# Attention on one core: the value products of the tile two back move ahead of the first two projection steps

## The chip, the cores and the metric

The kernel runs on one core of a Trainium2 chip. The metric is the device time of one execution in microseconds; where several executions were timed, it is their median. Engine names are those of the profile: PE (TensorE matmul), PEld (its weight loads), DVE (VectorE), ACT (ScalarE), POOL (GpSimd), SP (the queue that issues most DMAs).

## What is computed

One layer of a hybrid streaming encoder over 1024 prompt rows and 32 sample rows: a gated DeltaNet mixer, a chunk-band softmax attention, a merge of the two, and a mixture of experts. The change touches the attention alone:

```python
qb, kb, vb = [t.reshape(Bn, T, HB, DHB) for t in jnp.split(qkv_b, 3, axis=-1)]
# band attention: own chunk of 64 rows and the 8 before it, 8 heads of 64
s = jnp.einsum('bnqhd,bnkhd->bnhqk', qc, kb).astype(jnp.float32) * (Dh ** -0.5) + bias[None, None]
s = jnp.where(valid[None, :, None, None, :], s, -jnp.inf)
p = jax.nn.softmax(s, axis=-1).astype(v.dtype)
o = jnp.einsum('bnhqk,bnkhd->bnqhd', p, vb)
```

The 32 sample rows attend to a cache of 512 rows and to themselves.

## The kernel before

`phase_attention` works through 4 pairs of heads (`p`, `PAIRS` = 4), and for each pair through 9 tiles of 128 query rows (`TILES` = 9; the last one holds the 32 sample rows). Tile `t` sees up to `KT` = 5 tiles of keys, so tiles 0 to 3 are narrower (128, 256, 384, 512 keys) and tiles 4 to 7 have 640; the sample tile has 544.

Each engine runs its own hand-written order, and counters (semaphores) tie them together. On PE the loop index `i` runs from 0 to `TILES + 1`, and in round `i` these pieces come:

- `scores(p, i)` (L1668): query times keys into the PSUM tensors `sc0`, `sc1`, one for each head of the pair. It waits for `x_ready`, by which DVE has read the scores before.
- `turn_v(p + 1, i - NJ)` (L1646) in rounds 3, 4 and 5, while a next pair exists: three transposes of the next pair's values into the PSUM tensor `psy`. ACT copies them out to `v` (`take_v`, L1558, or L1560 and L1561 in round 5) and counts `vt_taken`.
- `step(n)`: n steps of the generator `fill`. For pairs 0 to 2 it is `products(p + 1)`, the projection of the next pair's queries, keys and values. A step is one k of 8 of an output block: three matmuls of 352 columns (`split_matmul`, L145 to L147, high and low parts) into the PSUM tensor `pja`. A block is 8 steps, that is one round; ACT copies it out (`take`, L1548) and counts `pj_taken`, for which the next block's first step waits. The 9 blocks fill rounds 0 to 8; rounds 9 and 10 find the generator empty. In pair 3 `fill` is another product (`modulation`, L1714), and the counts of steps differ.
- `values(p, i - 2)` (L1697) from round 2: the softmax weights of the tile two back, turned, times the values, also into `psy`, columns 0 to 127. It waits for `pt_taken` (ACT has copied that tile's turned weights to `pt`, L1578), for `y_taken` (DVE has copied the output before out of `psy`, L1799) and for `vt_taken` (ACT has copied the values that `turn_v` of the same round left in `psy`).
- `turn(p, i - 1, e)` (L1678) for the two heads e: the transposes of the softmax weights of the tile before into `pst`, each followed by ACT's copy.

DVE adds the bias to the scores and takes the row maximum, ACT takes the exponential, DVE scales by the reciprocal of the sum. `FILL` = 2. ACT's order in a round is `take_v`, two exponentials, two copies of `pst`, then `take` and, every third round in pairs 0 and 1, `high` (L1535), a copy of a whole weight tile for a later pair.

Of the kernel before, what the change touches and what calls it, by code (L numbers as in the profile page):

```python
# [1357 lines left out]
def phase_attention(nc, c):  # L1358
# [7 lines left out]
    FILL = 2  # L1366
    with ExitStack() as ctx:
# [35 lines left out]
        STEPS = {1: 2, 2: 1, 3: 2, 4: 1, 5: 2, 6: 1, 7: 2, 8: 1, 9: 2, 10: 2}  # L1403
# [15 lines left out]
        def tile(p, t):  # L1419
            return TILES * p + t + 1  # L1420
# [9 lines left out]
        with nc.Block() as block:  # L1430
# [186 lines left out]
            def _(pe):  # L1617
# [15 lines left out]
                def products(p):  # L1633
                    for o in range(3):
                        for j in range(NJ):
                            yield from product(p, o, j, pj)

                def turn_v(p, j):

                    if j == 0 and p > 0:  # L1640
                        pe.wait_ge(s["pj_taken"], job(p, 0, NJ - 1))
                    if j > 0:
                        pe.wait_ge(s["vt_taken"], NJ * p + j)
                    for t in range(NJ * j, NJ * j + NJ):
                        r = rows_of(t)
                        tr = pe.transpose(psy[0:r, (t - NJ * j) * P:(t - NJ * j + 1) * P],  # L1646
                                          vT[:, t * P:t * P + r], c.consts[:, C_ID, :])
                    tr.then_inc(s["vt_ready"], 1)

                def scores(p, t):  # L1650
                    if t == 0 and p == 0:
                        pe.wait_ge(s["qz"], 1)
                    elif t == 0:
                        pe.wait_ge(s["pj_taken"], job(p, 2, NJ - 1))
                    if t > 0 or p > 0:
                        pe.wait_ge(s["x_ready"], unit(p, t, 0) - 1)
                    first, n, nk = keys(t)
                    if t == TILES - 1:
                        pe.wait_ge(s["k_in"], 16 * p + 16)
                    cuts = [(0, min(nk, BAND))] + ([(BAND, nk)] if nk > BAND else [])  # L1660
                    for a, b in cuts:
                        for e in range(2):
                            lo, hi = e * DHB, e * DHB + DHB
                            if t < TILES - 1:
                                rhs = kT[p % 2][lo:hi, first * P + a:first * P + b]
                            else:
                                rhs = kc[lo:hi, :] if a == 0 else kT[p % 2][lo:hi, PR:ROWS]
                            mm = pe.matmul(sc[e][:, a:b], qT[p % 2][lo:hi, t * P:(t + 1) * P], rhs, start=True, stop=True)  # L1668
                    mm.then_inc(s["sc_ready"], 1)

                def turn(p, t, e):
                    n = keys(t)[1]
                    pe.wait_ge(s["p_norm"], unit(p, t, e))
                    if unit(p, t, e) > 1:
                        pe.wait_ge(s["pt_taken"], unit(p, t, e) - 1)
                    for k in range(n):
                        m = SR if t == TILES - 1 and k == n - 1 else P
                        tr = pe.transpose(pst[0:m, k * P:(k + 1) * P], pr[tile(p, t) % 2][e][:, k * P:k * P + m], c.consts[:, C_ID, :])  # L1678
                    tr.then_inc(s["pt_ready"], 1)

                def values(p, t, vjobs):
                    first, n, _ = keys(t)
                    pe.wait_ge(s["pt_taken"], unit(p, t, 1))
                    if t > 0 or p > 0:
                        pe.wait_ge(s["y_taken"], tile(p, t) - 1)
                    pe.wait_ge(s["vt_taken"], vjobs)
                    if t == TILES - 1:
                        pe.wait_ge(s["v_in"], 16 * p + 16)
                    for k in range(n):
                        m = SR if t == TILES - 1 and k == n - 1 else P  # L1690
                        for e in range(2):
                            cols = slice(e * DHB, e * DHB + DHB)
                            if t < TILES - 1:
                                lhsT = v[p % 2][:, first + k, cols]
                            else:
                                lhsT = vc[:, k, cols] if k < n - 1 else v[p % 2][0:SR, TILES - 1, cols]
                            mm = pe.matmul(psy[cols, 0:P], lhsT, pt[e][0:m, k * P:(k + 1) * P],  # L1697
                                           start=(k == 0), stop=(k == n - 1))
                    mm.then_inc(s["y_ready"], 1)
# [3 lines left out]
                def modulation():  # L1703

                    pe.wait_ge(s["pj_taken"], job(PAIRS - 1, 2, NJ - 1))
                    for i in range(MSTEPS):
                        k = i % KD
                        for half in range(2):
                            n = 2 * i + half
                            pe.wait_ge(wm_in[n % RM], 16 * (n // RM + 1))  # L1710
                        if i == KD:
                            pe.wait_ge(s["m_taken"], 2)
                        for j in range(4):
                            mm = pe.matmul(pj[32 * j:32 * j + 32, :], c.sc[:, k, :],  # L1714
                                           ring[(2 * i + j // 2) % RM][:, j % 2 * 512:j % 2 * 512 + 512], start=(k == 0), stop=(k == KD - 1))
                        mm.then_inc(s["m_step"], 1)
                        yield
# [15 lines left out]
                def gate_steps(count):  # L1733
                    for _ in range(count):
                        next(gate, None)

                for p in range(PAIRS):
                    fill = products(p + 1) if p + 1 < PAIRS else modulation()

                    def step(n):  # L1740
                        for _ in range(n):
                            next(fill, None)

                    for i in range(TILES + 2):
                        if i < TILES:
                            scores(p, i)
                        vjob = p + 1 < PAIRS and NJ <= i < 2 * NJ
                        if vjob:
                            pe.wait_ge(s["y_taken"], tile(p, i - 3))
                            turn_v(p + 1, i - NJ)  # L1750
                        last = p == PAIRS - 1
                        step(0 if last else FILL)
                        if i >= 2:
                            values(p, i - 2, NJ * (p + 1) + (i - NJ + 1 if vjob else NJ if p + 1 < PAIRS and i >= 2 * NJ else 0))
                        step(min(1, STEPS.get(i, 0)) if last else FILL)
                        if last and i >= TILES:
                            gate_steps(1)
                        if 1 <= i <= TILES:
                            turn(p, i - 1, 0)
                        step(max(0, STEPS.get(i, 0) - 1) if last else FILL)  # L1760
                        if last and i == TILES:
                            gate_steps(2)
                        if 1 <= i <= TILES:
                            turn(p, i - 1, 1)
                        step(0 if last else FILL)
                        if last and i == TILES:
                            gate_steps(2)
# [1291 lines left out]
```

## Time and profile before

| | |
|---|---|
| median of 3 runs | 1803.95 us (1801.12 to 1804.87) |
| the profiled execution, its own time | 1802.99 us |
| its span, first to last instruction | 1800.8 us |
| mean granted PE clock | 0.971 |
| PE busy | 1669.3 us, 93% |
| attention, pairs 0, 1, 2 | 753 to 959 us of the span |
| attention, pair 3 | 959 to about 1029 us |

The span is what the trace covers; the execution's own time is 2.2 us longer. In the rows a line of a timeline gives the start, the duration, the engine, the source line, the tile written and the tiles read, the shape and the count of merged instructions; in square brackets stands how long the engine was idle before it and what released it. Matmuls overlap in the pipeline, so the time that one takes from the queue is the distance from its start to the next start, and not its duration.

### The profile page before, as it was taken

How to read it: one execution, taken by the hardware profiler on the slowest of the kernel's cores; microseconds unless marked ns; L12 is line 12 of the kernel's file. 1: busy time of each engine (PE TensorE's matmuls, PEld its weight loads, DVE VectorE, ACT ScalarE, POOL GpSimd, SP SyncE). 2: the span in 40 equal slices, each digit the busy share in tenths (PEclk: the TensorE clock that was granted, in tenths of full speed). 3: DMA queues.
4: the chain of work that ended last, by engine and by line, in shares of the span. 5: the costliest groups of instructions: out<-in, count | busy, mean ns of one | idle time of the engine just before them, and what ended most of it. 6: DMA issues, size and time to landing. Idle time of an engine off the chain costs nothing. (4 is left out here: it accounts for less than half of the span.)

```text
span 1800.8 us, 31640 instructions
## 1 busy us (share of the span) xinstructions
PE 1669.3 (93%) x11989; PEld 1435.4 (80%) x11990; DVE 1061.0 (59%) x2222; ACT 758.1 (42%) x1472; POOL 160.9 (9%) x142
## 2 busy tenths in 40 slices
PE   4799999999999999999998999998998988999990
PEld 2598999999999999887884699998996865666650
DVE  7557857668685774454445311115339976777766
ACT  2555565555556564354444322222103114444434
POOL 0110000000000000100000000000000004444440
PEclk8799999999999999999999999999999989999995
DMA  9511021120202111302126422114123358988866
GB/s 341 183 64 52 25 79 40 52 69 23 79 25 79 40 54 40 129 13 87 53 82 236 162 77 88 41 36 130 37 107 135 141 198 324 316 280 285 246 181 216
DMA packets 69062, 218.08 MB, mean 121 GB/s; under 512 B 9412, under 2 KB 15324, under 8 KB 64324
## 3 DMA queue, kind: packets, MB, share of 16 engines
q1 hardware_dynamic: 61444, 189.02, 29.5%
q0 software_dynamic: 7488, 27.27, 6.2%
q8 instruction: 90, 1.47, 0.3%
q14 instruction: 40, 0.33, 0.1%
HBM read 176.40 MB, written 42.48 MB: 122 GB/s over the span
## 5 line engine op out<-in xcount | busy, mean ns | idle before, releaser
L145 PE MATMUL bk<-hT_high,w_high 128*128 128x352 f32 x840 | 294.7, 351 | 1.1 <-DVE ssq L1316 1.1
L147 PE MATMUL bk<-hT_high,w_low 128*128 128x352 f32 x840 | 271.9, 324 | 0.0
L146 PE MATMUL bk<-hT_low,w_high 128*128 128x352 f32 x840 | 271.4, 323 | 0.0
L145 PEld LDWEIGHTS bk<-hT_high,w_high 128*128 128x128 f32 x840 | 159.5, 190 | 5.3 <-DVE ssq L1316 1.2
L146 PEld LDWEIGHTS bk<-hT_low,w_high 128*128 128x128 f32 x840 | 159.9, 190 | 0.0
L147 PEld LDWEIGHTS bk<-hT_high,w_low 128*128 128x128 f32 x840 | 158.8, 189 | 0.0
L1097 DVE SCALAR_TENSOR_TENSOR f<-raw,cw,f 128x1059 f32<-128x1059 f32 x72 | 97.1, 1349 | 76.7 <-ACT UV L772 66.9
L145 PE MATMUL pg<-hT_high,w_high 128*128 128x352 f32 x360 | 116.2, 323 | 0.8 <-PEq L1430 0.8
L146 PE MATMUL pg<-hT_low,w_high 128*128 128x352 f32 x360 | 115.4, 321 | 0.0
L147 PE MATMUL pg<-hT_high,w_low 128*128 128x352 f32 x360 | 115.3, 320 | 0.0
L2747 PE MATMUL psD<-wdn,aTx 128*128 x192 | 87.0, 596 | 2.3 <-DVE ob L2879 1.6
L2861 DVE TENSOR_TENSOR ws_low<-wgu,ws_high 128x1024 fp32r<-128x1024 f32 x72 | 83.8, 1219 | 5.7 <-ACT ws_high L2789 4.9
L2789 ACT ACTIVATE ws_high<-wgu 128x1024 fp32r x72 | 70.9, 1048 | 37.5 <-issue 29.3
L1569 ACT ACTIVATE pr<-sx,num 128x640 f32<-128x640 f32 (+5 forms) x72 | 50.6, 702 | 55.5 <-DVE num L1785 52.9
L1998 DVE TENSOR_TENSOR w_low<-wraw,w_high 128x512 fp32r<-128x512 f32 (+1 forms) x30 | 17.4, 618 | 90.6 <-ACT w_high L1977 87.1
L2380 POOL TENSOR_TENSOR payload<-hit,share 128x648 f32<-128x648 f32 x1 | 1.9, 1922 | 747.2 <-DVE hit L2492 747.2
L145 PEld LDWEIGHTS pg<-hT_high,w_high 128*128 128x128 f32 x360 | 67.6, 188 | 1.1 <-issue 1.1
L1998 DVE TENSOR_TENSOR w_low<-wx,w_high 128x512 fp32r<-128x512 f32 (+1 forms) x30 | 17.4, 618 | 85.4 <-ACT w_high L1977 85.4
L146 PEld LDWEIGHTS pg<-hT_low,w_high 128*128 128x128 f32 x360 | 67.6, 188 | 0.0
L147 PEld LDWEIGHTS pg<-hT_high,w_low 128*128 128x128 f32 x360 | 67.5, 187 | 0.0
L145 PE MATMUL psU<-ws_high,xs_high 128*128 128x512 f32 x144 | 63.3, 440 | 3.1 <-DVE xs_low L2852 3.1
L145 PE MATMUL pu<-hT_high,w_high 128*128 128x352 f32 x192 | 62.8, 327 | 2.8 <-DVE w_low L1998 1.9
(486 smaller groups left out, 4086.3 us busy)
## 6 DMA issues: line engine op xcount, KB each, us to landing
wgu<-in_w_gu SPq DMA_DIRECT2D x16, 2048.0 KB, 8.7
wraw<-in_w_gdn SPq DMA_DIRECT2D x32, 512.0 KB, 3.6
wdn<-in_w_dn SPq DMA_DIRECT2D x16, 1024.0 KB, 13.2
wm<-in_w_mod SPq DMA_DIRECT2D x8, 1024.0 KB, 13.3
tmp_x<-x SPq DMA_DIRECT2D x16, 512.0 KB, 3.0
spare<-in_w_mod SPq DMA_DIRECT2D x15, 512.0 KB, 7.7
Dm<-tmp_g_rows SPq DMA_DIRECT2D x8, 576.0 KB, 5.2
EG<-tmp_g_rows SPq DMA_DIRECT2D x8, 576.0 KB, 6.2
```

The costliest lines, as they stand in the source:

```text
L145: pe.matmul(out, lh, rh, start=start, stop=False)
L146: pe.matmul(out, lh, rl, start=False, stop=False)
L147: return pe.matmul(out, ll, rh, start=False, stop=stop)
L1097: ins = dve.scalar_tensor_tensor(out=f[b][:, 0:CONVW], in0=raw[b][:, k:k + CONVW], scalar=cw[:, a, b, k:k + 1], in1=f[b][:, 0:CONVW], op0= ...
L1569: act.activation(pr[tile(p, t) % 2][e][:, 0:nk], x[e][:, 0:nk], ACT.Exp, scale=SCALE, bias=num[:, e, 1:2], accum_out=num[:, e, 2:3]).then_ ...
L1998: dve.tensor_tensor(lo[:, half(j, h), :], raw[j % 2][:, half(j, h), :], plain(hi[:, half(j, h), :]), ALU.subtract).then_inc(w_split, 1)
L2380: pool.tensor_tensor(payload[:, :, :, 1, :], hit[:, :, :, :], share[:, :, :].unsqueeze(3).to_broadcast(wide4), ALU.mult).then_inc(shares, 1)
L2747: mm = pe.matmul(psD[:, h * 512:(h + 1) * 512], aT[b][:, i, :], c.wdn[:, bass.ds(place, 1), i, h * 512:(h + 1) * 512].rearrange("p a c -> ...
L2789: act.activation(flat2(ws[b][0][:, PIECE * i:PIECE * (i + 1), :]), raw(place, i), ACT.Copy).then_inc(w_high, 1)
L2861: x = dve.tensor_tensor(flat2(low[:, part, :]), raw(place, i), plain(flat2(high[:, part, :])), ALU.subtract)
```

## The change

In each round of pairs 0 to 2 PE had: scores, (`turn_v`), two steps, values, two steps, turn, two steps, turn, two steps. Now the first two steps stand behind the values, joined to the two that were there already. Nothing else moves, and no instruction is added or removed. In pair 3 the first count was 0 and stays away, so its order is as before.

```diff
                         last = p == PAIRS - 1
-                        step(0 if last else FILL)
                         if i >= 2:
                             values(p, i - 2, NJ * (p + 1) + (i - NJ + 1 if vjob else NJ if p + 1 < PAIRS and i >= 2 * NJ else 0))
-                        step(min(1, STEPS.get(i, 0)) if last else FILL)
+                        step(min(1, STEPS.get(i, 0)) if last else 2 * FILL)
```

The first place is PE in round 3 of pair 0, one of the nine rounds with a `turn_v` (rounds 3, 4, 5 of three pairs). `sc` are the scores of tile 3, `psy<-consts,raw` is `turn_v`, `pja` are the matmuls of the steps, `psy<-pt,v` are the values of tile 1. Before:

```order
L1668 MATMUL sc<-raw 128x512 x2
L1646 MATMUL psy<-consts,raw 128x128 x3
L145 MATMUL pja<-hT_high,w_high 128x352
L146 MATMUL pja<-hT_low,w_high 128x352
L147 MATMUL pja<-hT_high,w_low 128x352
L145 MATMUL pja<-hT_high,w_high 128x352
L146 MATMUL pja<-hT_low,w_high 128x352
L147 MATMUL pja<-hT_high,w_low 128x352
L1697 MATMUL psy<-pt,v 64x128 x4
```

And in the changed kernel:

```order
L1668 MATMUL sc<-raw 128x512 x2
L1646 MATMUL psy<-consts,raw 128x128 x3
L1697 MATMUL psy<-pt,v 64x128 x4
L145 MATMUL pja<-hT_high,w_high 128x352
L146 MATMUL pja<-hT_low,w_high 128x352
L147 MATMUL pja<-hT_high,w_low 128x352
L145 MATMUL pja<-hT_high,w_high 128x352
L146 MATMUL pja<-hT_low,w_high 128x352
L147 MATMUL pja<-hT_high,w_low 128x352
```

The six matmuls that stood between `turn_v` and the values now stand behind the values, where six more follow.

The second place is PE in round 6 of pair 0, one of the twelve rounds with values and without `turn_v` (rounds 2, 6, 7, 8 of three pairs), as a piece of the difference:

```order
 L1668 MATMUL sc<-raw 128x128 x2
-L145 MATMUL pja<-hT_high,wa_high 128x352
-L146 MATMUL pja<-hT_low,wa_high 128x352
-L147 MATMUL pja<-hT_high,wa_low 128x352
-L145 MATMUL pja<-hT_high,wa_high 128x352
-L146 MATMUL pja<-hT_low,wa_high 128x352
-L147 MATMUL pja<-hT_high,wa_low 128x352
 L1697 MATMUL psy<-pt,v 64x128 x10
```

The values of the tile two back follow the scores at once. On DVE, ACT, POOL and SP the order is the same in both kernels.

## Rows read from the trace of the kernel before

**Rows 1.** The page: busy time and share of the span of PE.
```profile
PE 1669.3 (93%) x11989; PEld 1435.4 (80%) x11990; DVE 1061.0 (59%) x2222; ACT 758.1 (42%) x1472; POOL 160.9 (9%) x142
```

**Rows 2.** Windows, attention pairs 0 and 2: busy time (count) by engine, PEclk, DMA.
```profile
750.00:822.00 72.00, 67.96 (x498) 55.85 (x500) 36.14 (x130) 38.04 (x80) 0.00 (x0) 0.98 0.21 71
...
892.00:959.00 67.00, 65.24 (x492) 53.91 (x488) 29.44 (x122) 30.61 (x69) 0.00 (x0) 1.00 0.26 90
```

**Rows 3.** Timeline of PE, round 6 of pair 2, without `turn_v`.
```profile
929.23 1.35 PE L1668 MATMUL sc<-raw 64*128 64x512 f32 x8
930.51 0.43 PE L145 MATMUL pja<-hT_high,wa_high 128*128 128x352 f32 x1
930.77 0.32 PE L146 MATMUL pja<-hT_low,wa_high 128*128 128x352 f32 x1
...
931.42 0.32 PE L147 MATMUL pja<-hT_high,wa_low 128*128 128x352 f32 x1
931.67 1.31 PE L1697 MATMUL psy<-pt,v 128*64 128x128 f32 x20
```

**Rows 4.** Timeline of PE, round 0 of pair 2: second and 23rd matmul of eight joined steps.
```profile
892.32 0.32 PE L146 MATMUL pja<-hT_low,w_high 128*128 128x352 f32 x1
...
895.66 0.32 PE L146 MATMUL pja<-hT_low,w_high 128*128 128x352 f32 x1
```

**Rows 5.** Timeline of PE, round 3 of pair 0 and round 5 of pair 2: `turn_v`, values.
```profile
770.17 0.55 PE L1646 MATMUL psy<-consts,raw 128*128 128x128 f32 x3
771.61 0.66 PE L1697 MATMUL psy<-pt,v 128*64 128x128 f32 x8
...
922.47 0.55 PE L1646 MATMUL psy<-consts,raw 128*128 128x128 f32 x3
923.91 1.09 PE L1697 MATMUL psy<-pt,v 128*64 128x128 f32 x16
```

**Rows 6.** Timeline of ACT in the same two rounds, and in round 5 of pair 2.
```profile
769.58 1.05 ACT L1535 ACTIVATE w_high<-wraw 128x1024 fp32r<-128x1024 f32 x1
770.75 0.49 ACT L1558 ACTIVATE v<-psy 128x384 f32<-128x384 f32 x1
...
923.23 0.36 ACT L1561 ACTIVATE v<-psy 128x256 f32<-128x256 f32 x1
...
928.38 0.70 ACT L1578 ACTIVATE pt<-pst 128x640 f32<-128x640 f32 x1 [0.92 <-PE pst L1678]
```

**Rows 7.** Timeline of all engines at the phase's start: `turn_v`, its copy, the next `turn_v`.
```profile
751.24 0.55 PE L1646 MATMUL psy<-consts,raw 128*128 128x128 f32 x3 [0.58 <-ACT v L1558]
...
751.82 0.49 ACT L1558 ACTIVATE v<-psy 128x384 f32<-128x384 f32 x1 [0.64 <-PE psy L1646]
...
752.36 0.55 PE L1646 MATMUL psy<-consts,raw 128*128 128x128 f32 x3 [0.58 <-ACT v L1558]
```

**Rows 8.** Timeline of DVE, the end of round 5 of pair 2.
```profile
926.42 0.28 DVE L1799 COPY yb<-psy 128x128 f32<-128x128 f32 x1
```

**Rows 9.** Timeline of PE, round 5 of pair 3: scores, values, with nothing between.
```profile
989.83 1.35 PE L1668 MATMUL sc<-kT,qT 64*128 64x512 f32 x8
991.11 1.31 PE L1697 MATMUL psy<-pt,v 128*64 128x128 f32 x20
```

**Rows 10.** Timeline of PE, last values of a pair, second scores of the next, twice.
```profile
819.84 1.98 PE L1697 MATMUL psy<-pt,vc 128*64 128x128 f32 x16 [0.83 <-ACT pt L1581]
...
828.71 0.70 PE L1668 MATMUL sc<-kT,qT 64*128 64x256 f32 x4
...
890.24 1.09 PE L1697 MATMUL psy<-pt,vc 128*64 128x128 f32 x16 [0.83 <-ACT pt L1581]
...
896.07 0.70 PE L1668 MATMUL sc<-raw 64*128 64x256 f32 x4
```

**Rows 11.** Windows of these two places, columns as in rows 2.
```profile
819.50:823.00 3.50, 3.16 (x24) 2.37 (x24) 0.52 (x3) 0.29 (x1) 0.00 (x0) 0.54 0.00 0
...
890.00:893.50 3.50, 3.26 (x33) 2.80 (x34) 1.44 (x7) 0.19 (x1) 0.00 (x0) 1.00 0.18 59
```

**Rows 12.** Timeline of PEld, round 6 of pair 2.
```profile
930.77 0.19 PEld L147 LDWEIGHTS pja<-hT_high,wa_low 128*128 128x128 f32 x1
```

**Rows 13.** Timeline of PE, pair 3: a turn, with its wait, between other work.
```profile
983.34 0.63 PE L1678 MATMUL pst<-consts,pr 128*128 128x128 f32 x4 [1.42 <-ACT pt L1578]
```

## The prediction

> **What bounds the kernel now.** I began with the page: PE is busy for 93% of the span [rows 1]. Next came the windows, one for each pair of heads. In pairs 0 and 2 PE is busy for 67.96 of 72 us and for 65.24 of 67 us, while DVE and ACT are busy about half of that time [rows 2]. The timeline of PE inside a pair shows the same thing finer: scores, steps, values, turns follow one another without idle time, except in rounds 9 and 10, where no steps are left. So in pairs 0 to 2 PE's queue sets the pace. Every microsecond that PE gains or loses in a round arrives at the end, because pair 3 starts from PE's last values, each later phase starts from the one before, and nothing I found in the trace after the attention waits for something that was started before it.
>
> **What the change moves.** The instructions are the same ones. Two steps (six matmuls of 352 columns) stood in each round between scores or `turn_v` and the values. They served two ends there. They gave ACT time to clear `psy`, and they cost two changes of operand instead of one. Rounds 0, 1, 9, 10 of pairs 0 to 2 and all of pair 3 stay as they are: either there are no values, or no steps. What is left is 3 x 4 = 12 rounds without `turn_v` and 3 x 3 = 9 rounds with it.
>
> **The price of six matmuls in a joined run.** From the second to the 23rd matmul of a run of eight steps 21 spacings take 895.66 - 892.32 = 3.34 us [rows 4], which is 0.159 us each and 0.954 us for six. That is what the six cost behind the values, where they only lengthen a run.
>
> **The twelve rounds without `turn_v`.** Before, from scores to values pass 931.67 - 929.23 = 2.44 us [rows 3]. In pair 3 no steps stand between them, and there the same pieces of the same width take 991.11 - 989.83 = 1.28 us [rows 9]. After the change a round has 1.28 + 0.954 = 2.234 us for what took 2.44 us, a gain of 0.206 us. It comes from the run's start and end: the first projection matmul after other work holds the queue for 0.26 us instead of 0.16 (930.51 to 930.77), and from the last one to the values pass 0.25 us (931.42 to 931.67) [rows 3]. Twelve rounds: -2.47 us.
>
> Do the values find what they wait for? In the widest round ACT's copy of the turned weights ends at 928.38 + 0.70 = 929.08 [rows 6], and the values could now start at 929.23 + 1.28 = 930.51 [rows 3, 9]: 1.4 us to spare. DVE's copy out of `psy` ends at 926.70 [rows 8], 3.8 us ahead. Both are hidden behind the last two steps of the round before and the scores. If the scores' cover were gone, the weights' copy alone would not hold the values up (929.08 is before 929.23).
>
> **The nine rounds with `turn_v`.** Here a wait becomes bare. `turn_v` leaves the next pair's values in `psy`, the product writes into the same `psy`, so ACT has to copy first. What this takes is seen at the phase's start, where `turn_v` follows `turn_v` with nothing between: the copy starts 0.58 us after `turn_v` (751.24 to 751.82), lasts 0.49, and the next PE start comes 0.05 us later, at 752.36 [rows 7]. That is 1.12 us from start to start. In the rounds themselves the copy starts 0.58 us after `turn_v` too (770.17 to 770.75) [rows 5, 6]. Round 3 of pairs 0 and 1 is the one in which ACT has a long copy of weights ahead of it, and that one ends at 769.58 + 1.05 = 770.63, just before it is wanted [rows 6]. I take 0.58 + 0.49 + 0.06 = 1.13 us for rounds 3 and 4. In round 5 the copy is two instructions and ends at 923.23 + 0.36 = 923.59, so the values can start at 923.65, 1.18 us after `turn_v` at 922.47 [rows 5, 6].
>
> Before, from `turn_v` to the values pass 771.61 - 770.17 = 1.44 us, and the same in round 5 [rows 5]. After: 1.13 + 0.954 - 1.44 = +0.644 us in six rounds, 1.18 + 0.954 - 1.44 = +0.694 us in three: 3.86 + 2.08 = +5.94 us. Nothing fills the hole: behind the waiting values in PE's queue stand the four steps, which need nothing from ACT, and they have to wait with them. ACT and DVE have slack in these rounds, so no one else is held up by 0.65 us.
>
> Perfetto Trace Analysis of the Trainium skill, section Optimizing Tensor Performance, speaks against this order: independent groups of matmuls should rotate through different PSUM banks, so that the clearing of one runs under the next group. Here two groups in one tensor become neighbours, and by that rule each of the nine should show the clearing in full; the nine before showed none of it. It gives no figure of its own, and rows 7 show the pattern that it warns of.
>
> **The sum.** 5.94 - 2.47 = +3.5 us. On the profiled execution's own time that is 1802.99 + 3.5 = 1806.5 us. This execution lies 0.96 us under the median of the three runs, and on the median it would be 1803.95 + 3.5 = 1807.4 us. I give 1807.0, between the two: slower by 0.19%. A change of 0.2% (3.6 us) is about what a measurement of this kernel can tell from none, and the sum sits right under it.
>
> **Bounds.** The stall cannot be less than that of rows 7 less what `turn_v` itself takes from the queue, since the values cannot start ahead of the copy; a gain in its place is excluded by that. At most a wait costs what a wait for a copy costs in pair 3, 1.42 us idle [rows 13]; nine of those in place of about 0.83 would be +5.3 us more, but the copy there is wider and comes behind other work of ACT. The gain of a joined run lies between 0 and the 0.206 us worked out.
>
> **Rivals.**
> *Joining saves nothing* (0.12). If a run of projection matmuls has to load its weights in the open each time, the place of a run makes no difference, and only the nine stalls stay. Each is 1.13 or 1.18 us less the 0.30 that `turn_v` takes from the queue when no one waits (1.44 less the six matmuls at 0.159 and the 0.19 of the run's two ends): 6 x 0.83 + 3 x 0.88 = 7.6 us, 1802.99 + 7.6 = 1810.6. For it: each LDWEIGHTS lasts 0.19 us, longer than a spacing. Against it: that load starts at 930.77 together with the matmul ahead of it and costs no time of its own in the run [rows 3, 12]. TensorE: Matmul & The Clock Gate of the Trainium skill, Part 3, says that LDWEIGHTS overlaps running matmuls only when the row group differs. By that rule this rival would hold; in this trace the loads overlap in the same rows of the array, so the trace disagrees.
>
> *The clock hides it* (0.16). This is the case that ends not slower. At the end of pair 0 PE waits twice for ACT, and the granted clock falls to 0.54; at the end of pair 2 the same waits leave it at 1.00 [rows 11]. From the last values of the pair to the second scores of the next pass 828.71 - 819.84 = 8.87 us and 896.07 - 890.24 = 5.83 us [rows 10]: one fall costs 3.0 us. Three pairs end alike and one of them had it. If the moved work puts all three ends at the full level (2.4 GHz, against 1.2 GHz in the fall), the time is 1806.5 - 3.0 = 1803.5. With it the sum is still +0.5 us; it turns to faster once the nine stalls come to less than 0.77 us each instead of 0.83. The opposite, a second fall, gives 1809.5; I keep both as the width of the main case.
>
> *The stalls pull the clock down* (0.08). Nine holes of 0.83 us lie among transposes and half-width matmuls. If each pair's three rounds brought one fall at 3.0 us, the time would be 1806.5 + 9 = 1815.5. Against it: pair 3 has a hole of 1.42 us among just such work [rows 13], and the clock did not fall there.
>
> *As worked out* (0.64). That the change does nothing is no case: the order of PE's queue is different in 21 rounds.
>
> **How the numbers follow.** The main case lies at 1806.5 to 1807.4, so it splits at the bound of 3.6 us: 0.40 within 0.2%, 0.24 slower. The clock's case gives 0.12 within and 0.04 faster (its sum is +0.5 us; runs before spread by 3.7 us). The two others are slower. Faster 0.04, same 0.40 + 0.12 = 0.52, slower 0.24 + 0.12 + 0.08 = 0.44. The range goes from 1803.0 (no fall, a little under 1803.5) to 1811.0 (no gain from joining, 1810.6). Outside are the falls in the stalls, 0.08, and about 0.08 of the clock's case.
>
> **What the profile after would show.** The values of rounds 3, 4, 5 in pairs 0 to 2 would stand with about 0.5 to 0.6 us idle before them (the profile counts from the end of `turn_v`, 0.55 us long), released by ACT's L1558 or L1561, nine times, 1.13 to 1.18 us after `turn_v`. In the other twelve rounds 1.28 us (1.20 in round 8, 0.84 in round 2) from scores to values and no wait. Round 6 of pair 2, from scores to the next scores, would be 0.2 us shorter than before, rounds 3 to 5 0.65 us longer. The span of pair 1 or 2 without a fall would grow by 3 x 0.66 - 4 x 0.206 = 1.2 us. The prediction is wrong if the values in the nine rounds start later than 1.2 us after `turn_v`, if values in the twelve rounds wait for ACT, if a wait appears in pair 3 that was not there, or if the granted clock falls in the middle of a pair.

## The result

| | kernel before | changed kernel |
|---|---|---|
| median | 1801.66 us (20 executions, 1798.28 to 1804.97) | 1807.07 us (20 executions, 1801.80 to 1816.45) |
| ratio to before | | 1.0029, 95% interval 1.0017 to 1.0041 |
| profiled execution, own time | 1802.99 us | 1802.85 us |
| its span | 1800.8 us | 1800.6 us |

The changed kernel is slower by 0.29%. The predicted 1807.0 us is met nearly to the tenth, but that is luck: the median of the kernel before, 1803.95 us over its first three executions, came down to 1801.66 us over twenty, and the difference came out larger than forecast by about as much. The forecast of a difference was +3.5 us, the ratio says +5.2 us (3.1 to 7.4). The likeliest class of the forecast was a change within 0.2%. The measured 0.29% lies above that bound and is clear of zero, though its interval reaches down to 0.17%.

The two profiled executions are no measure of the difference: they took the same time. The one of before had the clock fall at the end of pair 0 [rows 10, 11], which cost it 3.0 us; the one after had no fall in pairs 0 to 2. The other 1.5 us of the +4.5 us read below lie outside the attention: its first scores start at 752.84 us before and at 751.84 us after, and the phases behind it took about 0.5 us less. So I read differences inside rounds at the full clock only.

### The profile page after: what moved, and what is told of

Same layout as the page of the kernel before. It is cut to its first block and busy times, and to the rows that moved or that the text cites. A ratio compares the mean times of both kernels' runs of the same rounds, so it can differ in the third digit from the quotient of the medians.

```text
span 1800.6 us, 31640 instructions
## 1 busy us (share of the span) xinstructions
PE 1666.5 (93%) x11989; PEld 1435.7 (80%) x11990; DVE 1061.8 (59%) x2222; ACT 758.5 (42%) x1472; POOL 160.4 (9%) x142
```

## The profile after

The windows of pairs 0, 1 and 2 of the changed kernel, each from its first scores to the first scores of the next; the columns are those of [rows 2]:

```profile
751.84:821.54 69.70, 65.13 (x492) 54.52 (x491) 35.03 (x127) 36.97 (x78) 0.00 (x0) 1.00 0.19 66
821.54:890.40 68.86, 65.05 (x493) 54.51 (x491) 33.07 (x126) 33.48 (x72) 0.00 (x0) 1.00 0.17 57
890.40:959.28 68.88, 65.07 (x493) 54.53 (x491) 29.71 (x123) 30.64 (x69) 0.00 (x0) 1.00 0.25 88
```

Pair 2 is clean in both kernels, that is without a fall of the clock inside: 67.37 us before (959.00 - 891.63) and 68.88 us after, +1.51 us, where the prediction expected 1.2. Three such pairs are +4.5 us. Where it comes from is in PE's list of waits over pairs 0 to 2 (who waited for whom, us in total, times, longest):

```profile
PE psy L1697 <- ACT v L1558: 4.0, 6, 0.7
PE pst L1678 <- ACT pt L1581: 2.8, 3, 0.9
PE psy L1697 <- ACT pt L1581: 2.5, 3, 0.8
PE psy L1697 <- ACT v L1561: 2.1, 3, 0.7
```

Lines one and four are new: nine waits of the values for ACT's copy of the next pair's values, 6.1 us of idle time. Lines two and three are the ends of the pairs, as before.

The timeline of PE in round 3 of pair 2, then in round 5, to be held against [rows 5]:

```profile
905.47 1.13 PE L1668 MATMUL sc<-raw 64*128 64x512 f32 x4
906.53 0.55 PE L1646 MATMUL psy<-consts,raw 128*128 128x128 f32 x3
907.75 0.66 PE L1697 MATMUL psy<-pt,v 128*64 128x128 f32 x8 [0.67 <-ACT v L1558]
908.34 0.43 PE L145 MATMUL pja<-hT_high,w_high 128*128 128x352 f32 x1
...
922.58 0.55 PE L1646 MATMUL psy<-consts,raw 128*128 128x128 f32 x3
923.84 0.40 PE L1697 MATMUL psy<-pt,v 128*64 128x128 f32 x3 [0.71 <-ACT v L1561]
```

And of ACT in the same round 3:

```profile
907.12 0.49 ACT L1558 ACTIVATE v<-psy 128x384 f32<-128x384 f32 x1 [1.07 <-PE psy L1646]
```

From `turn_v` to the values pass 907.75 - 906.53 = 1.22 us, and 1.26 us in round 5; forecast were 1.13 and 1.18. The copy starts 0.59 us after `turn_v` and lasts 0.49, as expected. But the values start 0.14 us after its end at 907.61, not 0.05 to 0.06. The prediction had set 1.2 us as the bound beyond which it would be wrong; both distances lie beyond it.

The timeline of PE in round 6 of pair 2, to be held against [rows 3, 9]:

```profile
930.10 1.35 PE L1668 MATMUL sc<-raw 64*128 64x512 f32 x8
931.38 1.31 PE L1697 MATMUL psy<-pt,v 128*64 128x128 f32 x20
932.63 0.43 PE L145 MATMUL pja<-hT_high,wa_high 128*128 128x352 f32 x1
...
937.89 1.13 PE L1668 MATMUL sc<-raw 64*128 64x512 f32 x4
```

Scores to values takes 1.28 us, without a wait, and the round is 7.79 us long, where it was 8.00.

## The experiments

Each was compared with the kernel before, run beside it on the same chip. Three columns come from the profiles: the length of pair 2 from first scores to the next pair's first scores, with no fall of the clock inside, and, in round 3, the distance from `turn_v` to the values and the idle time of PE just before them.

| kernel | pair 2, us | `turn_v` to values, us | idle ahead, us | ratio, 95% interval |
|---|---|---|---|---|
| before | 67.37 | 1.44 | 0 | 1 |
| changed | 68.88 | 1.22 | 0.67 | 1.0029 (1.0017 to 1.0041) |
| plain_only | 66.59 | 1.44 | 0 | 0.9979 (0.9969 to 0.9990) |
| turn_only | 69.63 | 1.22 | 0.67 | 1.0035 (1.0024 to 1.0047) |
| other_bank | 66.59 | 0.48 | 0 | 0.9974 (0.9965 to 0.9984) |
| before_other_bank | 67.38 | 1.44 | 0 | 0.9995 (0.9985 to 1.0006) |
| one_step | 67.43 | 1.22 | 0.19 | 0.9998 (0.9987 to 1.0008) |
| wait_first | not clean (pair 1: 68.60) | 1.13 | 0.58 | 1.0023 (1.0008 to 1.0038) |
| slow_copy | 69.98 | 1.62 | 1.07 | 1.0040 (1.0024 to 1.0055) |
| long_hole | 71.86 | 2.23 | 1.69 | 1.0067 (1.0052 to 1.0081) |

### The two halves of the change

plain_only moves the steps in the twelve rounds without `turn_v` alone (here and in turn_only the edit is shown against the kernel before):

```diff
-                        step(0 if last else FILL)
+                        step(FILL if vjob else 0)
                         if i >= 2:
                             values(...)
-                        step(min(1, STEPS.get(i, 0)) if last else FILL)
+                        step(min(1, STEPS.get(i, 0)) if last else FILL if vjob else 2 * FILL)
```

> The move is made only in the 12 rounds without turn_v (2, 6, 7, 8 of pairs 0 to 2); rounds 3, 4, 5 keep the two steps between turn_v and the values. Theory (joining a run of projection matmuls saves its open end): each of the 12 rounds is 0.19 to 0.21 us shorter, no wait ahead of the values, total -2.3 to -2.5 us, ratio to before 0.9987. Rival (joining saves nothing): 1.000, the rounds as long as before. Rival (the change costs something besides the nine waits): slower than before.

The timeline of PE of plain_only, round 6 of pair 2:

```profile
924.61 1.35 PE L1668 MATMUL sc<-raw 64*128 64x512 f32 x8
925.89 1.31 PE L1697 MATMUL psy<-pt,v 128*64 128x128 f32 x20
...
932.40 1.13 PE L1668 MATMUL sc<-raw 64*128 64x512 f32 x4
```

7.79 us again, against 8.00 before. Pair 2 is 0.78 us shorter, three pairs 2.3 us, and the timed ratio is 0.9979 (-3.8 us, 1.8 to 5.6). The rival of no saving falls.

turn_only moves them in the nine rounds with `turn_v` alone:

```diff
-                        step(0 if last else FILL)
+                        step(0 if last or vjob else FILL)
                         if i >= 2:
                             values(...)
-                        step(min(1, STEPS.get(i, 0)) if last else FILL)
+                        step(min(1, STEPS.get(i, 0)) if last else 2 * FILL if vjob else FILL)
```

> The move is made only in the 9 rounds with turn_v (3, 4, 5 of pairs 0 to 2). Theory: the values start 1.22 us (rounds 3, 4) and 1.26 us (round 5) after turn_v, as in the changed kernel, and each of the 9 rounds is 0.74 to 0.77 us longer than before: +6.9 us, ratio 1.0038. Rival (the waits pull the granted clock down in some executions): more than that, +8 to +10 us, with a wider spread of times than before. Rival (half of the loss comes from the other twelve rounds): +3 us.

Pair 2 grows by 2.26 us, three pairs by 6.8 us, and the ratio 1.0035 is 6.3 us. So the two halves add up: 6.8 - 2.3 = 4.5 us, the +1.51 us of the changed kernel three times.

### Another place for `turn_v`

other_bank is the changed kernel with the next pair's values turned into free columns of `pst` (`VB` = 640), from where ACT copies them; before_other_bank is the same edit on the kernel before.

```diff
-                        tr = pe.transpose(psy[0:r, (t - NJ * j) * P:(t - NJ * j + 1) * P],
+                        tr = pe.transpose(pst[0:r, VB + (t - NJ * j) * P:VB + (t - NJ * j + 1) * P],
...
-                            pe.wait_ge(s["y_taken"], tile(p, i - 3))
+                            pe.wait_ge(s["pt_taken"], unit(p, i - 2, 1))
...
-                            values(p, i - 2, NJ * (p + 1) + (i - NJ + 1 if vjob else ...))
+                            values(p, i - 2, NJ * (p + 1))
...
+                            pe.wait_ge(s["vt_taken"], NJ * (p + 1) + (i - NJ + 1 if vjob else ...))
                             turn(p, i - 1, 0)
```

> The changed kernel, with turn_v writing into the free columns 640 to 1023 of pst instead of psy; the wait for ACT's copy stands before the next turn, behind the four steps. Theory (the nine waits are the whole loss): no wait ahead of the values in any round of pairs 0 to 2; all 21 rounds are about 0.2 us shorter than before, -4.2 us against before, ratio 0.9977. Rival (values right behind turn_v or scores cost by themselves): +1 us or more against before, the rounds 3, 4, 5 still longer than before. Rival (a new wait of turn_v for the copies of pst): a hole ahead of turn_v of 0.1 us or more.

> Control: the kernel before, with turn_v writing into pst in the same way and the same changed waits. Theory: the same as before, ratio 1.000, within 0.5 us of the trace in every pair. Rival (the other place of turn_v itself gives or takes time): more than 1 us either way, which would have to be taken off the run with both.

The timeline of PE of other_bank, round 3 of pair 2, and the start of round 4:

```profile
901.13 1.13 PE L1669 MATMUL sc<-raw 64*128 64x512 f32 x4
902.19 0.55 PE L1647 MATMUL pst<-consts,raw 128*128 128x128 f32 x3
902.67 0.66 PE L1698 MATMUL psy<-pt,v 128*64 128x128 f32 x8
903.25 0.43 PE L145 MATMUL pja<-hT_high,w_high 128*128 128x352 f32 x1
...
907.96 1.13 PE L1669 MATMUL sc<-raw 64*128 64x512 f32 x4
```

And in the kernel before, round 3 of pair 0, the first projection matmul behind the `turn_v` that starts at 770.17 [rows 5]:

```profile
770.47 0.41 PE L145 MATMUL pja<-hT_high,w_high 128*128 128x352 f32 x1
```

The waits are gone and no new one has come. This version has the lowest ratio of all that were run, 0.26% under the kernel before (-4.7 us, 2.9 to 6.3), though the interval of plain_only overlaps it. But half of what I expected inside is not there. The round is 6.83 us long, and before it was 6.82: in the nine rounds with `turn_v` joining the run saves nothing. The reason is in the rows: the values come 0.48 us after `turn_v` even with nothing to wait for, where projection matmuls came after 0.30 us (770.17 to 770.47). 0.48 + 6 x 0.159 = 1.434 us, against the 1.44 us of before. So the clean pair is as long as in plain_only, 66.59 us, and the trace gives -2.3 us for both. The control is 67.38 us and 0.9995: in the trace the other place by itself does nothing. The timed 4.7 us is more than the trace gives, with an interval that ends at 2.9. But against its own control, which ran beside it and has the other place too, the medians are 1797.58 and 1800.82 us, 3.2 us apart, of which the trace accounts for 3 x 0.79 = 2.4; the rest is no more than the noise of twelve executions each. What the change costs in a round with `turn_v` is therefore 1.22 - 0.48 = 0.74 us of true waiting, out of the 0.76 us by which round 3 grew (7.59 against 6.83).

Which part of the other place matters is not shown. `psy` has 512 columns and `turn_v` uses 384 of them, so the values could also have gone to free columns of the same bank; that was not tried.

### The length of the hole

one_step puts one of the four steps back between `turn_v` and the values, in rounds 3, 4, 5:

```diff
+                        step(1 if vjob else 0)
                         if i >= 2:
                             values(...)
-                        step(min(1, STEPS.get(i, 0)) if last else 2 * FILL)
+                        step(min(1, STEPS.get(i, 0)) if last else 2 * FILL - 1 if vjob else 2 * FILL)
```

> The changed kernel, with one of the four steps put back between turn_v and the values in rounds 3, 4, 5 of pairs 0 to 2 and three behind them. Theory (what counts is how much work covers ACT's copy): the values still start 1.22 to 1.26 us after turn_v, the idle time ahead of them falls from 0.67 to about 0.2 us, rounds 3 to 5 are about 0.25 us longer than before instead of 0.76: 9 x 0.25 - 12 x 0.2 = about 0 us against before, ratio 1.000. Rival (any split of the run costs the same whatever covers the copy): as the changed kernel, 1.003.

The values still start 1.22 us after `turn_v`, with 0.19 us idle ahead. Round 3 is 0.26 us longer than before, pair 2 is 0.06 us longer and the ratio 0.9998, as expected.

slow_copy and long_hole go the other way. ACT's copy is cut into three or six copies, each waiting for the one before. The edit of slow_copy is shown; long_hole halves each of its three copies by columns.

```diff
+                    if p > 0:
+                        parts = [(slice(0, P), NJ * j + k, k) for k in range(NJ)]
...
+                        for n, (rows, to, k) in enumerate(parts):
+                            a = act.activation(dst[rows, to, :], src[rows, k, :], ACT.Copy)
+                            if n < NJ - 1:
+                                a.then_inc(slow, 1)
+                                act.wait_ge(slow, 2 * NJ * (p - 1) + 2 * j + n + 1)
```

> The changed kernel, with ACT's copy of the next pair's values in pairs 1 to 3 cut into three copies, each waiting for the one before (0.27 us each and about 0.2 between them). Theory (the wait is ACT's copy and nothing else): the values start 1.6 to 1.9 us after turn_v, each of the nine holes grows by what the copy grows, 0.4 to 0.7 us, so 3.6 to 6 us over the changed kernel, ratio to before 1.005 to 1.006. Rival (something else holds the values, the copy is hidden): as the changed kernel. Rival (holes pull the clock down): more than nine times the growth of a hole, and a granted clock under 1.00 in rounds 3 to 5 of a pair.

> The run with three copies again, since only six executions of it were timed. Theory A (hole costs its length): 1.0045, spread as before, clock 0.969 or more. Theory B (holes pull the clock down, more often than the 0.67 us holes of the changed kernel, in which 7 of 32 executions had a clock of 0.968 or less and lay 8 us or more over the fastest): at least 3 of 12 executions of that kind.

> The changed kernel, with ACT's copy of the next pair's values in pairs 1 to 3 cut into six copies, each waiting for the one before. The run with three such copies had the values 1.62 us after turn_v with 1.07 us idle ahead; I expect 2.1 to 2.4 us and 1.6 to 1.8 us idle here. Theory A (a hole costs its length and nothing else): 9 x 0.6 = 5 to 6 us over the run with three copies, ratio to before 1.007 to 1.008, granted clock 1.00 through rounds 3 to 5, times within 8 us of one another, whole-run clock 0.969 or more in all executions. Theory B (holes among transposes pull the clock down now and then, the longer the more often): single executions 10 us or more above the fastest, with a whole-run clock of 0.968 or less, in at least a third of them; perhaps a fall inside a pair in the profile.

The timeline of PE, round 3 of pair 2, of one_step, slow_copy and long_hole in this order, one fence each:

```profile
901.59 0.55 PE L1646 MATMUL psy<-consts,raw 128*128 128x128 f32 x3
...
902.81 0.66 PE L1697 MATMUL psy<-pt,v 128*64 128x128 f32 x8 [0.19 <-ACT v L1558]
```

```profile
909.89 0.55 PE L1656 MATMUL psy<-consts,raw 128*128 128x128 f32 x3
911.51 0.66 PE L1707 MATMUL psy<-pt,v 128*64 128x128 f32 x8 [1.07 <-ACT v L1563]
```

```profile
915.41 0.55 PE L1656 MATMUL psy<-consts,raw 128*128 128x128 f32 x3
917.64 0.62 PE L1707 MATMUL psy<-pt,v 128*64 128x128 f32 x7 [1.69 <-ACT v L1563]
```

Round 3 at the full clock is 7.09, 7.59, 7.96 and 8.60 us long for holes of 0.19, 0.67, 1.07 and 1.69 us. Less its hole each round is 6.89 to 6.92 us, so a longer hole costs what it is longer and nothing else. Against the 6.83 us of other_bank, which has no hole, each is another 0.06 to 0.09 us longer. That is how the profile counts: a hole begins where `turn_v` ends, 0.55 us after its start, while values that need not wait start after 0.48 us.

The distances came as expected. Both ratios are somewhat under the expected ones: slow_copy 1.0040, and 1.0047 (1.0033 to 1.0060) in its second run, where 1.005 to 1.006 was expected at first and 1.0045 then; long_hole 1.0067 for 1.007 to 1.008, with the expected value inside its interval.

### The order of the waits

wait_first asks for `vt_taken` ahead of the other two waits of the values instead of behind them:

```diff
                     first, n, _ = keys(t)
+                    pe.wait_ge(s["vt_taken"], vjobs)
                     pe.wait_ge(s["pt_taken"], unit(p, t, 1))
                     if t > 0 or p > 0:
                         pe.wait_ge(s["y_taken"], tile(p, t) - 1)
-                    pe.wait_ge(s["vt_taken"], vjobs)
```

> The changed kernel, with the wait for ACT's copy of the next pair's values asked first of the three waits of the values, not last. In the changed kernel the values start 0.14 us after the end of that copy, where turn_v after the same copy, and the values after the copy of the weights, start 0.05 to 0.06 us after. Theory (the wait that is asked last is the dear one): the distance falls from 0.14 to 0.06 us, values 1.13 us after turn_v, 0.7 us in all. Rival (the place among the waits is of no account): 1.22 us as before.

The timelines of PE and of ACT, round 3 of pair 2:

```profile
905.08 0.55 PE L1646 MATMUL psy<-consts,raw 128*128 128x128 f32 x3
906.20 0.66 PE L1697 MATMUL psy<-pt,v 128*64 128x128 f32 x8 [0.58 <-ACT v L1558]
```

```profile
905.66 0.49 ACT L1558 ACTIVATE v<-psy 128x384 f32<-128x384 f32 x1 [1.07 <-PE psy L1646]
```

The values start 0.05 us after the end of the copy (906.15). They come 1.12 to 1.13 us after `turn_v` in the six rounds of this kind, and 1.17 in the three round 5. A round is 0.09 to 0.13 us shorter, and pair 1 is 68.60 us instead of 68.86, 0.8 us in three pairs. The timed ratio cannot separate this from the changed kernel.

The difference could have been read in the kernel before. These are ACT's copies and what PE starts behind them at the end of pair 2:

```profile
955.32 0.57 ACT L1581 ACTIVATE pt<-pst 128x512 f32<-128x512 f32 x1
956.04 0.74 PE L1678 MATMUL pst<-consts,pr 128*128 128x128 f32 x5 [0.93 <-ACT pt L1581]
...
956.98 0.57 ACT L1581 ACTIVATE pt<-pst 128x512 f32<-128x512 f32 x1
957.61 0.66 PE L1697 MATMUL psy<-pt,vc 128*64 128x128 f32 x8 [0.83 <-ACT pt L1581]
```

The turn asks for the copy last of two waits and starts 0.15 us after its end (955.89). The values ask for the same kind of copy first of four and start 0.06 us after (957.55). In wait_first these last values ask for it second, and they start 0.10 us after.

### The clock

The changed kernel was run twice more:

> The changed kernel itself, beside the others of this call. Theory from its trace (three pairs of 1.5 us): +4.5 us, ratio 1.0025. If the waits also pull the clock down in some executions: +5.4 us or more, ratio 1.003 or more, and single times over 1810 us that the kernel before does not have.

> The changed kernel a third time, for the share of executions with a low clock and for a second trace of it. Theory B: about 2 or 3 of 12 executions over 1811 us with a whole-run clock of 0.968 or less, and with luck the profile shows where the clock fell, inside rounds 3 to 5 of a pair. Theory A: none; the seven seen so far were chance.

The ratios were 1.0031 (1.0015 to 1.0048) and 1.0018 (1.0009 to 1.0027). The third run's profile is of its slowest execution, 1812.86 us. These are its windows at the ends of pairs 0 and 1:

```profile
821.70:828.50 6.80, 6.80 (x38) 5.92 (x33) 3.24 (x19) 0.98 (x4) 0.00 (x0) 0.50 0.49 187
893.40:900.20 6.80, 6.80 (x37) 5.92 (x38) 3.25 (x19) 0.98 (x4) 0.00 (x0) 0.50 0.51 166
```

The clock fell to its lower level (1.2 GHz) at these two ends of pairs, where the profiled execution of the kernel before has one such fall [rows 10, 11] and the first one of the changed kernel none, and it fell in no round 3, 4 or 5. In the profiles of the changed kernel, turn_only, wait_first and slow_copy, 63 holes of 0.58 to 1.07 us in rounds 3 to 5 in all, none brought a fall. A longer hole can. Two windows of long_hole, round 3 of pair 1 and round 3 of pair 2:

```profile
842.00:849.50 7.50, 5.81 (x33) 5.21 (x32) 4.38 (x14) 3.75 (x12) 0.00 (x0) 0.77 0.00 0
915.00:922.50 7.50, 5.81 (x43) 4.98 (x40) 3.27 (x13) 3.65 (x12) 0.00 (x0) 1.00 0.44 168
```

One of its nine holes of 1.66 to 1.69 us is followed by a fall, and that round takes 10.12 us instead of 8.60.

Longer holes stand in pair 3 of every kernel, and most are followed by a fall. In the kernel before, a turn of round 1 and a window behind it:

```profile
971.72 0.41 PE L1678 MATMUL pst<-consts,pr 128*128 128x128 f32 x2 [2.52 <-ACT pt L1578]
...
973.30:976.80 3.50, 3.50 (x23) 1.18 (x25) 3.13 (x13) 1.64 (x5) 0.00 (x0) 0.51 1.05 389
```

In 11 of the 13 traces a fall begins within 2 us of the end of this hole. In the two others (wait_first and the third of the changed kernel) the hole is 2.28 and 2.51 us long and none follows. The hole of 1.42 us two rounds later [rows 13] brought none in any trace.

What stays open: of 43 timed executions of the changed kernel 7 had a mean granted clock of 0.965 to 0.968 and took 1811.3 to 1816.5 us, while none of the kernel before beside them took over 1808.6. They came in two of the three series, 3 of 20 and 4 of 12, and none came in the 11 of the third, whose slowest execution had 0.972. So after_again looked like the rival of the clock (1.0031, four single times over 1811 us) and after_third did not. None of the seven was profiled, so where the clock fell in them is not known. One of eight executions of wait_first also had 0.966 and took 1809.84 us, while none of the 78 executions of the kernel before whose clock is known had less than 0.968. The longer holes of slow_copy brought none in 12 executions, nor did those of long_hole in 6, which speaks against the holes as the direct cause. The seven also weigh on the size of the change: the medians of the three series differ by 5.4, 3.9 and 3.6 us.

## Why the prediction was right, and where it was off

- **PE sets the pace, and what it loses arrives at the end.** Shown: the trace gives +4.5 us over three pairs, the timed ratios 1.0029, 1.0031 and 1.0018 are 5.2, 5.6 and 3.2 us. No wait appeared in pair 3 that was not there before.
- **Twelve rounds gain 0.206 us each.** Right: 7.79 against 8.00 us, alone in plain_only, 0.78 us for the four rounds of a pair, where 0.82 was forecast. From the rule of the Trainium skill that the prediction weighed (TensorE: Matmul & The Clock Gate, Part 3, loads overlap only where the row group differs) it drew that there would be no gain; these rows disagree with it. The same Part also lets a load go ahead into a background weight buffer, which would fit them; no run here shows that buffer.
- **Nine rounds wait for ACT's copy.** The mechanism was right; the term was 5.94 us and measured 3 x 2.26 = 6.8 us (turn_only). Of the missing 0.9 us, 0.8 is the place of the wait: I took the 0.05 to 0.06 us of an instruction whose last open wait was asked earlier or alone. wait_first has that distance, and the changed kernel 0.14 us. This is the term that was off, and with it the prediction's own sign of being wrong came true: the values start 1.22 and 1.26 us after `turn_v`, over the bound of 1.2, with 0.67 to 0.71 us idle where 0.5 to 0.6 was forecast. The kernel before showed the dearer start in its turns, and the prediction did not look there. The rule of Perfetto Trace Analysis in the Trainium skill (Optimizing Tensor Performance), that independent groups should rotate through different banks, agrees with other_bank: with `turn_v` in another bank no wait is left. That a place in the same bank would not have done as well is not shown.
- **The worked sum** was +3.5 us, just under the bound of 3.6; with that term right it would have been 6.8 - 2.5 = +4.3 us, just over. So the split of the main case, 0.40 within the bound and 0.24 over it, would have gone the other way. The upper bound of a stall mixed two measures: 1.42 us is idle time, and the 0.83 us that it was set against is a distance between starts less what `turn_v` takes. The idle time to set against it is 0.67 us.
- **Joining saves nothing** falls for the twelve rounds (plain_only). In the nine it holds where no one waits (other_bank), for another reason: the half-width values behind `turn_v` start 0.18 us later than projection matmuls there.
- **The stalls pull the clock down** was not seen in any trace of holes up to 1.07 us. It was seen once at 1.69 us. Against this rival the prediction named the hole of 1.42 us in pair 3; it left out the one of 2.52 us in the same pair, behind which the clock falls. The seven slow executions leave it undecided for the changed kernel.
- **The clock hides it**: falls at the start of pair 0 and at the ends of pairs come in some executions and not in others of the same kernel. In pairs 0 to 2 the first trace of before has one fall, and the three of the changed kernel have none, one and two. One fall hid 3.0 us of the difference between the two first profiles. The median did not move as that rival wanted: it rose in all three series.

## What to carry to other kernels

A step that looks like filler between two users of one PSUM tensor may be the cover of the copy between them: before it is moved, take the distance from the first user to the end of the copy and on to the start behind it (here 1.22 us), and leave at least that much work in place. Moving work pays only where nothing has to be covered, so make such a move round by round; here the move in twelve rounds gains 0.2% and in nine it loses 0.35%. Where a difference is a few microseconds, compare the length of an undisturbed repetition in both traces, because one fall of the clock and small differences in other phases hid 4.5 us between the two profiled executions here.

## What was not expected of the hardware

- The place of the open wait among several has a price: the same instruction starts 0.14 us after the event when its wait is asked last of three, and 0.05 us after when it is asked first. A single wait also takes 0.05 us [rows 7]. Why the place matters is not shown.
- What three transposes take from PE's queue depends on what follows: 0.30 us before projection matmuls, 0.48 us before the half-width value matmuls.
- Between holes of 0.19 and 1.69 us the round grows by what the hole grows, to 0.03 us, as long as the clock stays.
- A hole of 2.5 us was followed by a fall of the clock in most traces, one of 1.69 us once in nine, and none of up to 1.07 us in rounds 3 to 5.
